# Modulation by columns on transposed tokens, and a state-space mixer whose products stand inside its scan loop

**Profile.** One profiled execution on the slowest core, in us unless ns is written; L12 is line 12 of the kernel. 1 busy time (PEld: TensorE's weight loads), 2 busy tenths in 40 slices (PEclk: granted clock), 3 DMA queues, 4 the chain that ended last, 5 costly groups with the idle time before them and its releaser, 6 DMA issues. The chain is left out here.

```text
span 1978.9 us, 17751 instructions
## 1 busy us (share of the span) xinstructions
PE 1555.8 (79%) x6307; PEld 1020.7 (52%) x6307; DVE 1167.0 (59%) x2088; ACT 617.1 (31%) x959; POOL 560.6 (28%) x559
## 2 busy tenths in 40 slices
PE   6899989965958667777567739577699967669997
PEld 1445466643833223333223314455599856659985
DVE  2433237644636777677777576496576447746743
ACT  2588252210122122221224231101344334434432
POOL 0100000000447777777777776000000004000000
PEclk9799998766979878888878879889799979679999
DMA  9022234402589999999999998300555533124551
GB/s 346 6 80 85 100 114 140 158 24 85 194 292 354 401 410 408 403 409 407 365 388 408 384 361 331 128 0 24 188 181 183 175 128 130 43 85 148 182 194 52
DMA packets 156000, 420.21 MB, mean 212 GB/s; under 512 B 19100, under 2 KB 19964, under 8 KB 155912
## 3 DMA queue, kind: packets, MB, share of 16 engines
q0 software_dynamic: 73728, 268.47, 35.0%
q1 hardware_dynamic: 71576, 140.84, 21.1%
q10 hardware_dynamic: 10608, 9.77, 1.5%
HBM read 417.98 MB, written 1.05 MB: 212 GB/s over the span
## 5 line engine op out<-in xcount | busy, mean ns | idle before, releaser
L665 PE MATMUL bank<-arena 128*128 128x512 f32 (+7 forms) x1768 | 479.6, 447 | 147.1 <-ACT arena L1409 96.3
L665 PEld LDWEIGHTS bank<-arena 128*128 128x128 f32 (+2 forms) x1768 | 296.0, 222 | 334.3 <-issue 202.2
L665 PE MATMUL bank<-ring,arena 128*128 128x512 f32 x736 | 341.9, 625 | 113.2 <-ACT arena L1409 76.4
L665 PEld LDWEIGHTS bank<-ring,arena 128*128 128x128 f32 x736 | 147.2, 202 | 304.1 <-issue 242.4
L625 POOL DMA_INDIRECT arena<-in_peer_u,arena x144 | 159.2, 1106 | 493.4 <-DVE arena L2130 447.8
L1721 DVE TENSOR_TENSOR w_split<-ring,w_split 128x2048 fp32r<-128x2048 f32 (+1 forms) x78 | 175.7, 2253 | 186.9 <-ACT w_split L1566 186.2
L1721 DVE TENSOR_TENSOR arena<-arena 128x512 f32<-128x512 f32 (+7 forms) x281 | 211.2, 765 | 85.9 <-ACT arena L1291 43.1
L2140 DVE SCALAR_TENSOR_TENSOR arena<-arena 128x1024 f32<-128x1024 f32 x144 | 175.0, 1226 | 81.8 <-DMA arena<-in_peer_u,arena 78.2
L1566 ACT ACTIVATE w_split<-ring 128x2048 fp32r<-128x2048 f32 (+1 forms) x78 | 146.5, 1878 | 194.0 <-PE bank L665 188.1
L665 PE MATMUL bank<-x_high,w_split 128*128 128x256 f32 x1024 | 188.7, 287 | 4.0 <-DVE x_low L1721 4.0
L665 PE MATMUL bank<-arena,ring 128*128 128x256 f32 (+1 forms) x608 | 173.2, 447 | 6.7 <-ACT arena L1245 2.1
(11 more groups left out here) (243 smaller groups left out, 1394.3 us busy)
## 6 DMA issues: line engine op xcount, KB each, us to landing
ring<-in_mlp_w SPq DMA_DIRECT2D x64, 1024.0 KB, 5.5
ring<-in_w_ada SPq DMA_DIRECT2D x24, 1024.0 KB, 7.5
ring<-in_w_in SPq DMA_DIRECT2D x16, 1024.0 KB, 7.6
ring<-in_peer_w_query SPq DMA_DIRECT2D x8, 1024.0 KB, 6.3
ring<-in_att_w_in SPq DMA_DIRECT2D x8, 1024.0 KB, 5.1
ring<-in_w_out SPq DMA_DIRECT2D x4, 1024.0 KB, 6.3
arena<-in_norm_g ACTq DMA_DIRECT2D x8, 512.0 KB, 4.6
ring<-in_att_w_out SPq DMA_DIRECT2D x4, 1024.0 KB, 5.0
```

Of the source, the lines that this page charges most:

```text
L665: return nc.tensor.matmul(o, lhsT, rhs, start=first, stop=last)
```

**Timings so far.**

- Time, median of 3 runs: 1976.2 us (1974.9 to 1989.12)
- The profiled execution's own time: 1980.74 us
- Its span in the trace: 1978.9 us
- Mean granted TensorE clock: 0.865 of full speed
- TensorE busy: 1555.8 us, 79%
- VectorE busy: 1167.0 us, 59%
- ScalarE busy: 617.1 us, 31%
- GpSimd busy: 560.6 us, 28%
- From the span's start to the first projection product: 65.7 us
- S5 mixer, from its first input product to its last output product: 1267.9 to 1390.0 us

**Task.**

```python
def modulate(x, shift, scale):
    return layer_norm(x) * (1.0 + scale) + shift
...
    m_l = jax.nn.silu(c) @ w_ada[i] + b_ada[i]
    m_c = jax.nn.silu(c_ctx) @ w_ada[i] + b_ada[i]
    sh1_l, sc1_l, g1_l, sh2_l, sc2_l, g2_l = [t[:, None, :] for t in jnp.split(m_l, 6, axis=-1)]
    sh1_c, sc1_c, g1_c, sh2_c, sc2_c, g2_c = jnp.split(m_c, 6, axis=-1)
    u_l = modulate(x, sh1_l, sc1_l) @ w_in[i]
    u_c = modulate(xc, sh1_c, sc1_c) @ w_in[i]
...
def s5_mixer(h, w_in, lam_re, lam_im, log_dt, b_re, b_im, c_re, c_im, d_skip, w_glu, w_out):
    u = (h @ w_in).reshape(bsz, seq, SSM_GROUPS, SSM_CH)
...
    bu_re = jnp.einsum('bsgc,gpc->bsgp', u, bbar_re)
    bu_im = jnp.einsum('bsgc,gpc->bsgp', u, bbar_im)
...
    _, _, xs_re, xs_im = lax.associative_scan(combine, (a_re, a_im, bu_re, bu_im), axis=1)
    y = (jnp.einsum('bsgp,gcp->bsgc', xs_re, c_re)
         - jnp.einsum('bsgp,gcp->bsgc', xs_im, c_im)
         + d_skip[None, None] * u)
    z = jax.nn.gelu(y.reshape(bsz, seq, SSM_WIDTH))
    z = z * jax.nn.sigmoid(z @ w_glu)
    return z @ w_out
```

**Change tried.** The first modulation is no longer spread over the partitions: with tokens transposed, shift and scale are one number per partition, so TensorE makes them as columns (four products of two columns and four for the bias per column group). The tokens are normalized and transposed between the row products, VectorE copies them out of PSUM, and VectorE and ScalarE then modulate them in place, each half of the blocks. For the later modulations the bias is added in the row products. In the mixer only the first quarter of the input products stands ahead of the loop, and the others are made in it, as are most gate products. The products that drive the next round are issued ahead of the outputs of the last one. GpSimd takes two of the three operations that turn the scanned states back, and the scan's buffer is double. The gated outputs are multiplied in four pieces, and the output products run token tile by token tile.

```diff
-        xs = carve(35840, 2, L)
-
-        turned = [carve(27136, 2, 2, L), carve(28160, 2, 2, L)]
+        xs = [carve(35840, 2, L), carve(36352, 2, L)]
+
+        turned = [carve(31232, 2, 2, L), carve(32256, 2, 2, L)]
...
+            for j in range(NSTATE):
+                pool.wait_ge(scanned, j + 1)
+                if j >= 2:
+                    if (j - 2) % 4 == 3:
+                        wait_bank_full(pool, jobs[f"y{(j - 2) // 4}"])
+                    else:
+                        pool.wait_ge(y_used, j - 1 - (j - 2) // 4)
+                X, T = xs[j % 2], turned[j % 2]
+                pool.tensor_tensor(T[:, 0, :, :], X, er[:, j:j + 1, :].to_broadcast([P, 2, L]), ALU.mult).then_inc(x_state, 1)
+                pool.tensor_tensor(T[:, 1, 1, :], X[:, 0, :], ei[:, j, :], ALU.mult).then_inc(x_state, 1)
...
-            for n in range(5):
-                if n < 4:
-                    pe_ada_rows(pe, n)
-                if n:
-                    pe_ada_spread(pe, n - 1)
+            pe_ada_rows(pe, 0)
+            pe_ada_rows(pe, 1)
+            pe_ada_cols(pe, 0)
+            pe_transpose(pe, "in", h_in, 2)
+            pe_ada_rows(pe, 2)
+            pe_ada_cols(pe, 1)
+            pe_transpose(pe, "in", h_in, 4, 2)
+            pe_ada_rows(pe, 3)
+            pe_ada_cols(pe, 2)
+            pe_ada_cols(pe, 3)
...
+                                        start=k < 4, stop=k >= 4 and (c > 0 or n < 4), tile_position=(0, 32 * c))
+            if n >= 4:
+                pe.wait_ge(load_b[n % 4], 16 * (n // 4 + 1))
+                last = nc.tensor.matmul(ps(job)[0:32, :], ones[0:1, 0:32], b_rows[1][:, n % 4, :],
+                                        start=False, stop=True, tile_position=(0, 0))
...
+        def pe_ada_cols(pe, n):
+
+            if n == 0:
+                wait_bank_free(pe, jobs["cols"])
+            wait_read_out(pe, jobs[f"ada{n}"])
+            pe.wait_ge(load_b[n], 16)
+            for c in range(4):
+                o, cc = ps(jobs["cols"])[:, 8 * n + 2 * c:8 * n + 2 * c + 2], slice(c * P, (c + 1) * P)
+                mm(o, m_rows[0][:, n % 2, cc], select[:, :, 0], True, False)
+                last = mm(o, b_rows[0][:, n, cc], ones[0:1, 0:2], False, True)
+            last.then_inc(full(jobs["cols"]) if n == 3 else cols_used, 1)
...
         def pe_s5(pe):
             pe_transpose(pe, "ssm", h_tok_s, 2)
             wait_transposed(pe, "ssm", 0, 2)
-            pe_feature(pe, jobs["ssm_in"], tile_no["ssm_in"], KC, 4, L, lambda k: hT_s[:, k, :], 2)
-            for j in range(2):
-                wait_read_out(pe, jobs["ssm_in"] + j)
-            for j in range(8):
-                wait_read_out(pe, jobs["BT"] + j)
-            pe.wait_ge(s5_c, 1)
+            for m in range(2):
+                wait_weights(pe, tile_no["ssm_in"] + m)
+
+            def inputs(a, ks):
+
+                job = jobs[f"ssm_u{a}"]
+                if ks and ks[0] == 0:
+                    wait_bank_free(pe, job)
+                for k in ks:
+                    last = mm(ps(job)[:, 0:L], wtile(tile_no["ssm_in"] + k // HALF)[:, k % HALF, a * P:(a + 1) * P],
+                              hT_s[:, k, :], k == 0, k == KC - 1)
+                if ks and ks[-1] == KC - 1:
+                    last.then_inc(full(job), 1)
 
             def output(j):
                 a = j // 4
                 if j % 4 == 0:
                     wait_bank_free(pe, jobs[f"y{a}"])
-                pe.wait_ge(x_state, j + 1)
+                pe.wait_ge(x_state, 2 * (j + 1))
+                pe.wait_ge(turned_back, j + 1)
                 for c in range(2):
                     for part in range(2):
                         last = mm(ps(jobs[f"y{a}"])[:, 0:L], Cz[part][:, j, :], turned[j % 2][:, c, part, :],
                                   (j % 4, c, part) == (0, 0, 0), (j % 4, c, part) == (3, 1, 1))
                 last.then_inc(*((full(jobs[f"y{a}"]), 1) if j % 4 == 3 else (y_used, 1)))
 
-            for j in range(NSTATE):
+            def gate(a, b):
+
+                job = jobs["glu"] + b
+                if a == 0:
+                    wait_bank_free(pe, job)
+                if b == 0:
+                    pe.wait_ge(z_ready, a + 1)
+                    if a == 0:
+                        wait_weights(pe, tile_no["glu"])
+                last = mm(ps(job)[:, 0:L], wtile(tile_no["glu"])[:, a, b * P:(b + 1) * P], zT[:, a, :], a == 0, a == 3)
+                if a == 3:
+                    last.then_inc(full(job), 1)
+
+            inputs(0, list(range(KC)))
+            for j in range(8):
+                wait_read_out(pe, jobs["BT"] + j)
+            pe.wait_ge(s5_c, 1)
+            def drive(j):
+
                 job = jobs[f"bu{j}"]
+                if j % 4 == 0:
+                    wait_read_out(pe, jobs[f"ssm_u{j // 4}"])
                 wait_bank_free(pe, job)
                 for r in range(2):
                     last = mm(ps(job)[:, r * L:(r + 1) * L], BT[:, r, j, :], uT[:, j // 4, :], True, True)
                 last.then_inc(full(job), 1)
+
+            drive(0)
+            for j in range(NSTATE):
+                a, k = divmod(j, 4)
+                if j < 12:
+                    inputs(a + 1, ([0, 1, 2], [3, 4, 5], [6, 7])[k] if k < 3 else [])
+                if j + 1 < NSTATE:
+                    drive(j + 1)
                 if j:
                     output(j - 1)
+                if j >= 7:
+                    gate((j - 7) // 4, (j - 7) % 4)
             output(NSTATE - 1)
-            for j in range(4):
-                pe.wait_ge(z_ready, j + 1)
-            pe_feature(pe, jobs["glu"], tile_no["glu"], HALF, 4, L, lambda k: zT[:, k, :], 2)
-            pe.wait_ge(y_ready, 1)
-            for n in range(2):
-                pe_token(pe, jobs["ssm_out"] + 2 * n, tile_no[f"ssm_out{n}"], HALF, [tile_of(zT, t) for t in range(TT)])
+            for j in range(NSTATE, NSTATE + 7):
+                gate((j - 7) // 4, (j - 7) % 4)
+            for t in range(TT):
+                for n in range(2):
+                    job = jobs["ssm_out"] + 2 * t + n
+                    if t == 0:
+                        wait_weights(pe, tile_no[f"ssm_out{n}"])
+                    wait_bank_free(pe, job)
+                    for k in range(4):
+                        if t == 0 and n == 0:
+                            pe.wait_ge(y_ready, k + 1)
+                        last = mm(ps(job)[:, :], zT[:, k, t * P:(t + 1) * P], wtile(tile_no[f"ssm_out{n}"])[:, k, :],
+                                  k == 0, k == 3)
+                    last.then_inc(full(job), 1)
...
-            for n in range(5):
-                if n < 4:
-                    act_ada_rows(act, n)
-                if n:
-                    act_ada_spread(act, n - 1)
-            act_transposed(act, "in", hT, 4)
+            for n in range(4):
+                act_ada_rows(act, n)
+            wait_bank_full(act, jobs["cols"])
+            columns = ps(jobs["cols"])[:, 0:32].rearrange("p (s k w) -> p s k w", s=2, w=2)
+            step(act, "act", act.activation(mod_cols[:, 0], columns[:, 0], ACT.Copy))
+            read_out(act, act.activation(mod_cols[:, 1], columns[:, 1], ACT.Identity, bias=ones[:, 0:1]), jobs["cols"])
+            for j in range(8):
+                wait_read_out(act, jobs["T_in"] + j)
+            for k in range(1, KC, 2):
+                for w in range(2):
+                    h = hT[:, k, L * (1 - w):L * (2 - w)]
+                    ins = act.activation(h, h, ACT.Identity, bias=mod_cols[:, 0, k, w:w + 1], scale=mod_cols[:, 1, k, w:w + 1])
+                    if w == 0:
+                        step(act, "act", ins)
+                mark(act, ins, odd_modulated)
...
+            inputs_out(0)
             for a in range(4):
+                if a < 3:
+                    inputs_out(a + 1)
...
-            def modulated(i):
-                w = 1 if i < 2 else 0
-                do(normalized(h_in[:, i, :], toks[i], i))
-                do(tt(h_in[:, i, :], h_in[:, i, :], mod1[:, 2 + w, :], ALU.mult))
-                mark(dve, tt(h_in[:, i, :], h_in[:, i, :], mod1[:, w, :], ALU.add), tok_ready)
-
-            for n in range(4):
+            for i in range(4):
+                mark(dve, normalized(h_in[:, i, :], toks[i], i), tok_ready)
+            for j in range(8):
+                t, g = divmod(j, 2)
+                wait_bank_full(dve, jobs["T_in"] + j)
+                read_out(dve, dve.tensor_copy(hT[:, 4 * g:4 * g + 4, t * P:(t + 1) * P],
+                                              ps(jobs["T_in"] + j)[:, :].rearrange("p (k t) -> p k t", k=4)), jobs["T_in"] + j)
+            wait_read_out(dve, jobs["cols"])
+            for k in range(0, KC, 2):
                 for w in range(2):
-                    wait_read_out(dve, jobs[f"adab{n}"] + w)
-            for i in range(4):
-                modulated(i)
+                    h = hT[:, k, L * (1 - w):L * (2 - w)]
```

(133 more changed lines are left out.)

4 lines of the change are left out of this document (2 added, 2 removed).

**Outcome.** The edit saved 2.8% of the run time.

The changed kernel takes 1931.75 us, the kernel before 1980.08 us on the same chip (medians of four runs each), 48 us or 2.4% less. The ratio, which leaves out one slower run of the changed kernel (1956.38 us), is 0.9719, with a 95% interval of 0.9681 to 0.9756, a gain of 2.8%.

The account below looks back on a forecast made before the run. Two chains nothing else hides, the start and the mixer (its loop with VectorE nearly always busy), were taken to bound the kernel: 15 + 11 + 14.4 + 5.7 = 46 us, 1976.2 - 46 = 1930 us, range 1916 to 1947 us.

Parts of the forecast that it names:

- The start: Before the projections: column products and in-place modulation replace spreads and row operations; projections from about 50.5 us, 15 us gained.
- the column products: In the start, counted from 24.16 us: column products estimated at 4 x 2.2 us.
- the transposes: In the start, after the column products in the count: four transposed tiles estimated at 2 us each.
- The head of the mixer: Ahead of the mixer's loop: only 8 of 64 input products, 14.05 us in all, still stand there; 11 us gained.
- The loop: Mixer loop: VectorE hands two operations to GpSimd, saving 0.95 us a round, 15 us.
- they fit well beneath the rest of the round: Mixer loop: GpSimd's 1.30 and 0.73 us (2.03 us) fit beneath a remaining VectorE round near 3.9 us.
- a milder miss: Mixer loop: GpSimd and VectorE delay each other on every shared round, which could take back 14 us.
- The end of the loop: Last round of the mixer loop: it waits for GpSimd, 0.6 us lost.
- most gate products in the loop: Behind the loop: of 9.25 us from gate products' start to the output products, 3.5 us stay; 5.7 us gained.
- The stages between the start and the mixer: Between start and mixer: stages shift unchanged, since their weights are already loaded; no gain.
- The feared fall of the granted clock: Whole kernel: TensorE's clock falls from 0.865 to 0.82, costing some 80 us, about 2010 us; slower by over 1% given 0.02.

**Why the prediction was right, and in which terms it missed.**

The forecast was 1930 us, from 46 us of gain; the median came out at 1931.75 us. That it is so close is partly luck: the four stages that were to gain 46 us gained 39.1 us in the traces, and 8.9 us came from a stage that was to gain nothing. The main cause of the outcome is what it was taken for: two stretches in which nothing hides the work were made shorter. With the changed start alone the kernel took 1959.02 us against 1984.87 us, with the changed mixer alone 1957.07 us, and the product of their ratios, 0.9717, is the joined 0.9719 within the intervals. In the traces the start brings 14.8 us and the mixer 7.8 + 11.9 + 4.6 = 24.3 us. Term by term:

- The start, forecast 15 us: 14.8 us. The first projection product moved from 65.72 to 50.94 us. With one number per partition the shift and scale need products of two columns (0.38 us) in place of spreads of 512 columns (1.1 us, and 2.1 us at half clock), the transposes no longer wait for them, and modulating in place takes 5 us on two engines. Of the 14.8 us, 3.2 us lie ahead of the modulation, which begins at 45.81 instead of 49.02 us, and 11.6 us in it: 5.1 us pass from there to the projections instead of 16.7 us, since no transposes follow it. Two terms of this sum missed and made up for each other: the column products, put at 8.8 us, took 11.7 us, 1.7 us of it because the last of the four groups ran at half clock (0.59 us a product in place of 0.38 us), and the transposes, put at 8 us, took 5.1 us. The stage itself varies with the clock: the old start ended at 65.72 and 68.69 us in two executions, the new one at 50.6 to 52.5 us in six.
- The head of the mixer, forecast 11 us: 7.8 us. The step that missed is the price of the products left in front, which were taken at the full clock that those of the kernel before had. The forecast spoke of 8 of 64; the 64 are records, two for each product, and 8 of 32 are left. At full clock 8 take 3.69 us, measured in the kernel with only the wide operation on GpSimd, so 10.4 of the 14.05 us could go; in the changed kernel they ran mostly at half clock (1.2 of 2.4 GHz) and took 6.09 us. In four of the five executions with 8 products in front these took 5.9 to 6.1 us, in one 3.69 us; the 32 products took 14.05 us in the kernel before and with all of them put back in front, and 16.15 us with the changed start alone. TensorE had been idle for 16.2 to 16.5 us before the transposes in all eight, so that idle time alone does not decide which clock the products get. Where the clocks are alike the forecast comes out nearly right: with slow products the whole head took 22.9 us in the kernel with the changed start alone and 12.7 us in the changed kernel (10.2 us less), and with fast ones 20.5 us in the kernel before and 10.1 us in the one with only the wide operation on GpSimd (10.4 us less).
- The loop, forecast 15 us: 11.9 us. That the two moved operations leave VectorE's round was right: put back on VectorE, they bring the loop from 67.4 to 78.6 us. The step that failed is that they fit well beneath the rest of the round. They fit in time (1.51 + 0.72 us under 4.19 us), but GpSimd's narrow operation still runs for 0.45 us when VectorE's first addition starts, and this takes 0.73 in place of 0.41 us: the pair takes 1.07 instead of 0.76 us in 12 of the 16 rounds, 12 x 0.31 = 3.7 us. The first round, and the three in which VectorE first adds the skip term (0.48 us), show 0.76 us. The prediction had named this delay as a milder miss that could take back all 14 us; it took a quarter of them. That it is GpSimd's operation that holds up the addition is shown by taking it away: with the narrow one back on VectorE every pair took 0.76 us, though another operation was then held up.
- The end of the loop, forecast 0.6 us lost to GpSimd's latency: 1.8 us, since the last output products started at 1321.70 us and VectorE's last operation had ended at 1319.84 us. With most gate products in the loop, which was forecast to bring 5.7 us, the rest of the end is 6.4 us shorter, so that both together made 4.6 us.
- The stages between the start and the mixer, forecast unchanged: 8.9 us shorter in the profiled executions. This step left the clock out. With an identical program there, five kernels (the changed one and four variants of its mixer) spent 1174.7 to 1220.9 us in this stretch, and the 46.2 us between the extremes are 46.1 us of TensorE's busy time, at a mean granted clock of 0.87 and 0.83. The 8.9 us that made up for the three terms that were too high are therefore no effect that can be put down to the change.
- The feared fall of the granted clock did not come: its mean was 0.874 after 0.865.

That the drives are issued ahead is not what made the loop fast, but it keeps it so: with them behind the outputs the loop took 70.8 us, since the outputs now wait for GpSimd. The input products inside the loop cost nothing: with all 24 of them put back in front it still took 67.4 us.

On the held-up additions the Trainium skill, "SBUF — State Buffer", section "Who interferes with whom", says that a VectorE instruction with two inputs in SBUF and a GpSimd instruction that reads SBUF contend for a shared read interface, that the shared ports are an exclusive lock, and that the order of issue decides who waits. The traces agree: the same VectorE operation takes 0.42 us when it starts 0.04 us ahead of GpSimd's and 1.48 us when it starts 0.30 us behind it, and then ends 0.28 us after GpSimd's; multiplications with one input in PSUM stay at 1.29 us a pair beside either.

What stays open: the times gained more than the changed stages show. The changed start alone gained 26 us by time (21 to 35 us by the interval), 15 us of them in its own stage, and the joined ratio is worth some 55 us of 1980 us, where the stages show 39.1 us. In the profiled executions the stretch between start and mixer was 4.5 us shorter with the start alone and 8.9 us shorter with both, and 6.7 us shorter with the changed mixer behind the old start, all within what the clock does there. No run tells whether the change also makes the clock fall less often there.

**What to carry to other kernels.**

Before an operation is moved from VectorE to GpSimd, look not only at whether its time fits under the rest of the round, but at which VectorE operations with two SBUF inputs start while it runs, and let those with an input in PSUM fall beside it. Products that feed a loop bound by another engine can stand inside it for nothing, if each round's feed is issued ahead of work that waits for a slow engine. Compare variants by their stages: where TensorE's clock moves between two levels, the same program can differ by 46 us in a stretch, nearly as much as this whole change brought.

**What the runs showed of the hardware that was not expected.**

- Giving GpSimd less to do made the loop longer: with one operation instead of two on it, 86.1 us instead of 67.4 us, and longer than the 78.6 us with none. A VectorE operation of 0.42 us took 1.48 us in all 16 rounds, because one operation of 0.43 us had come in front of it and GpSimd's started in between.
- GpSimd's 128x512 multiplication took 1.51 us in the loop, where VectorE's operation had begun 0.04 us earlier, against 1.30 us in the attention of the kernel before. No run here takes VectorE's operation away, so that this is the reason is not shown.
- Eight products of 128x256, behind 16.19 us without a TensorE operation and 3.3 to 3.7 us of transposes, took 6.09 us in one execution and 3.69 us in another of the same program up to there. The Trainium skill, "TensorE: Matmul & The Clock Gate", section "What's actually happening", tells of two clock levels, 1.2 and 2.4 GHz, and of one kernel showing different numbers of slow matmuls from run to run; the traces here agree with both (granted clock 0.62 against 0.86 over the head of the mixer, 12.7 and 10.1 us long).
